# The gate's second product in single tiles among the first chunk's levels, and the later decays and the next chunk's entry in pieces

## What was changed

The eight gate tiles are called one at a time: `gate(0)` behind the first chunk's `first`, the others between its level products, 4 and 5 together. ScalarE evacuates each in the same places. Both engines now split weights only up to the gate's own last chunk ahead of the recurrence; the splits beyond it are done at the end of the first chunk's levels. On VectorE the identity addition of `first` becomes a function of its own, `with_identity`, which for the chunks after the first is called behind the evacuation of the third level; the later decays run as 2, 3 and 3 tiles behind the fourth level's first evacuation, its second, and the fifth level's.

```diff
--- before.py
+++ after.py
@@ -822,7 +822,9 @@
             mixed("g1b", 5, ("rk_g1_2", 0), 1, 32, parts=False)
             bonus(KT - 2)
             bonus(KT - 1)
-            for k in range(KT):
+
+            def gate(k):
+
                 b = opened()
                 if k == 0:
                     pe.wait_ge(s_gpl, 2)
@@ -1025,6 +1027,8 @@
             tokens("tk", 0, kT)
             tokens("tb", 0, aT)
             first(0)
+            gate(0)
+
             def centred(c):
 
                 t0, n = W0[c], WS[c]
@@ -1055,6 +1059,8 @@
                 if c > 1:
                     from_state(c - 1)
                     centred(c - 2)
+                if c == 0:
+                    gate(1)
                 doubled(c, 0)
                 if old:
                     fill(c - 1)
@@ -1075,20 +1081,31 @@
                     gram("kr", c + 1, kT)
                 if c == NW - 2:
                     bonuses(1)
+                if c == 0:
+                    gate(2)
                 doubled(c, 2)
                 if new:
                     tokens("tb", c + 1, aT)
                 if c > 1:
                     varied(c - 2)
+                if c == 0:
+                    gate(3)
                 off_diagonal(c, 3)
                 if c > 1:
                     keep(c - 1)
                 if c == NW - 2:
                     bonuses(2)
+                if c == 0:
+                    gate(4)
+                    gate(5)
                 doubled(c, 3)
                 if old:
                     result(c - 1)
+                if c == 0:
+                    gate(6)
                 off_diagonal(c, 4)
+                if c == 0:
+                    gate(7)
                 if new:
                     first(c + 1)
                 if c == NW - 2:
@@ -1638,8 +1655,9 @@
             act.activation(GP.at(0, T2)[0], gl[:, 0:T2], ACT.Copy).then_inc(s_gph, 1)
             act.wait_ge(*taken["g1b"])
             act.activation(GP.at(T2, T2)[0], gl[:, T2:2 * T2], ACT.Copy).then_inc(s_gph, 1)
-            for k in range(KT):
-                ahead(("gb", k))
+            upper(last_chunk["gb", KT - 1])
+
+            def gate(k):
                 act.wait_ge(s_mm, done["gb", k])
                 took(("gb", k), act.activation(gT[:, k, :], psum_of("gb", k)[:, 0:T2], ACT.Copy))
 
@@ -1754,18 +1777,29 @@
                     gains(2)
                 if c > 1:
                     varied(c - 2)
+                if c == 0:
+                    gate(3)
                 off_diagonal(c, 3)
+                if c == 0:
+                    gate(4)
+                    gate(5)
                 doubled(c, 3)
                 if not new:
                     gains(3)
                 if old:
                     added(c - 1)
+                if c == 0:
+                    gate(6)
                 off_diagonal(c, 4)
+                if c == 0:
+                    gate(7)
                 if new:
                     first(c + 1)
                 if old:
                     result(c - 1)
                 doubled(c, 4)
+                if c == 0:
+                    ahead(("gb", KT - 1))
             centred(NW - 2)
             updates(NW - 1)
             varied(NW - 2)
@@ -2368,7 +2402,7 @@
             dve.wait_ge(s_mm, done["bonus", KT - 1])
             dve.wait_ge(s_zp, 2)
             took("bonus", dve.tensor_copy(bon[0:16, :], psum_of("bonus")[0:16, 0:T2]))
-            ahead(("gb", KT - 1))
+            lower(last_chunk["gb", KT - 1])
 
 
             def every(ap, w=KT):
@@ -2379,6 +2413,8 @@
                 n = WS[c]
                 kept = v3(con(2, "before", 128), 2)[:, :, 0:n].unsqueeze(1).to_broadcast([P, 4, 2, n])
                 dve.wait_ge(s_mm, done[name, c])
+                if name == "br" and c == 2:
+                    dve.wait_ge(s_mm, done["gb", KT - 1])
                 if name == "kr" and c >= 2:
                     dve.wait_ge(s_mm, done["fill", c - 2])
                 elif c >= 3:
@@ -2388,6 +2424,8 @@
                                                           v3(psum_of(name, c, hf), 4)[:, :, 0:2 * n].rearrange("p q (a t) -> p q a t", a=2),
                                                           kept, ALU.mult))
 
+            entered = {}
+
             def first(c):
                 n = WS[c]
                 d = EE[:, :, 0:n]
@@ -2396,8 +2434,12 @@
                 if c:
                     dve.wait_ge(s_mm, done["d0", c - 1])
                 dve.tensor_tensor(by_half(d), GB[c % 3][:, :, :, 0:n], every_pair(con(2, "l1", n)), ALU.mult).then_inc(s_vec, own.one())
-                dve.wait_ge(s_vec, own.n)
-                dve.tensor_tensor(d, d, every(id2[:, 0:n]), ALU.add).then_inc(s_e, 1)
+                entered[c] = own.n
+
+            def with_identity(c):
+                d = EE[:, :, 0:WS[c]]
+                dve.wait_ge(s_vec, entered[c])
+                dve.tensor_tensor(d, d, every(id2[:, 0:WS[c]]), ALU.add).then_inc(s_e, 1)
 
             def off_diagonal(c, l):
 
@@ -2472,6 +2514,7 @@
 
             gram("br", GB[0], 0)
             first(0)
+            with_identity(0)
             gram("kr", GK[0], 0)
             for c in range(NW):
                 new, old = c + 1 < NW, c > 0
@@ -2502,18 +2545,24 @@
                     biased(3)
                 if c == NW - 2:
                     bonuses(1)
-                if c == 0:
-                    for k in range(4):
-                        decayed(k, 1, s_fd)
                 doubled(c, 2)
+                if new:
+                    with_identity(c + 1)
                 off_diagonal(c, 3)
                 if c == NW - 2:
                     bonuses(2)
                 if c == 0:
-                    for k in range(4, KT):
+                    for k in range(2):
                         decayed(k, 1, s_fd)
                 doubled(c, 3)
+                if c == 0:
+                    for k in range(2, 5):
+                        decayed(k, 1, s_fd)
                 off_diagonal(c, 4)
+                if c == 0:
+                    for k in range(5, KT):
+                        decayed(k, 1, s_fd)
+                    ahead(("gb", KT - 1))
                 if c == NW - 2:
                     bonuses(3)
                 if old:
```

## What the kernel has to compute

```python
def wkv7_scan(r, w, k, v, a, b):
    def step(S, inp):
        r_t, w_t, k_t, v_t, a_t, b_t = inp
        sa = jnp.einsum("bhij,bhj->bhi", S, a_t)
        S = S * w_t[:, :, None, :] + sa[..., None] * b_t[:, :, None, :] + v_t[..., None] * k_t[:, :, None, :]
        y = jnp.einsum("bhij,bhj->bhi", S, r_t)
        return S, y
    ...

def rwkv7_time_mix(...):
    ...
    g = jax.nn.sigmoid(xg @ g1) @ g2
    ...
    decay = jnp.exp(-jnp.exp(w_log.astype(jnp.float32)))
    ...
    y = wkv7_scan(rh, decay.reshape(B, T, H, N), kh, vh, -kk, kk * ah)
    ...
    return ((yn + bonus) * g) @ w_o
```

## Baseline

| | |
|---|---|
| median of 3 runs | 1654.56 us (1651.6 to 1656.79) |
| profiled execution | 1655.76 us, span 1653.7 us |
| mean granted TensorE clock | 0.966 of full |
| busy share | PE 93%, PEld 88%, DVE 67%, ACT 50%, POOL 20% |
| chain that ended last | PE 78%, DVE 12%, issue 5%, ACT 3% |
| chain's largest lines | PE L499 76%, DVE w_lo L1909 2% |

### One profiled run, no edit

The page is one execution under the profiler, slowest core; times in us unless marked ns, Lnnn a source line. Parts: engine busy times, 40 slices in busy tenths (PEclk is TensorE's granted clock), DMA queues, the critical chain, the costliest instruction groups (busy, mean ns, idle before and its releaser), DMA issues.

```text
span 1653.7 us, 35624 instructions
## 1 busy us (share of the span) xinstructions
PE 1532.2 (93%) x14631; PEld 1456.5 (88%) x14631; DVE 1100.0 (67%) x1628; ACT 830.1 (50%) x1436; POOL 325.3 (20%) x349
## 2 busy tenths in 40 slices
PE   7878999999999968997987999999999997799998
PEld 7775899999999967876766999999999995599998
DVE  6966577657766477875567766557665579576753
ACT  5566644555444447743444544444444454664542
POOL 0603211112111132443201111111111141021100
PEclk9898899999999989999997999999999998899999
DMA  7540355564555523330002555555555541055553
GB/s 247 173 148 3 115 190 181 179 202 152 182 176 176 178 98 115 128 115 3 4 4 89 167 179 176 181 163 171 177 179 173 173 137 65 28 185 187 188 181 126
DMA packets 67697, 235.33 MB, mean 142 GB/s; under 512 B 8272, under 2 KB 11472, under 8 KB 67536
## 3 DMA queue, kind: packets, MB, share of 16 engines
q1 hardware_dynamic: 66096, 231.31, 43.0%
q10 hardware_dynamic: 1440, 1.76, 0.4%
HBM read 230.94 MB, written 1.05 MB: 140 GB/s over the span
## 4 chain that ended last, share of the span: by engine, by line
PE 78%; DVE 12%; issue 5%; ACT 3%; POOL 1%; DMA 0%; DVEq 0%; ACTq 0%; POOLq 0%
PE ps L499 76%; DVE w_lo L1909 2%; PE ps L507 1%; DVE rs L2439 1%; DVE cacc L2035 1%; DVE xraw L2283 1%; PE ps L896 1%; POOL sq L2839 0%; DVE scr L2642 0%; DVE ZZ L2407 0%; ACT sR L1449 0%; DVE sR L2138 0%; ACT w_hi L1288 0%; DVE hn L2271 0%; DVE sR L2143 0%
## 5 line engine op out<-in xcount | busy, mean ns | idle before, releaser
L1909 DVE TENSOR_TENSOR w_lo<-w_raw,w_hi 128x1024 fp32r<-128x1024 f32 x434 | 602.8, 1393 | 79.3 <-ACT w_hi L1288 79.2
L1288 ACT ACTIVATE w_hi<-w_raw 128x1024 fp32r<-128x1024 f32 x434 | 455.8, 1051 | 190.7 <-PE ps L499 182.9
L499 PE MATMUL ps<-x_hi,w_hi 128*128 128x272 f32 (+1 forms) x1800 | 521.8, 290 | 12.1 <-DVE w_lo L1909 11.9
L499 PE MATMUL ps<-x_hi,w_lo 128*128 128x272 f32 (+1 forms) x1800 | 518.2, 288 | 0.0
L499 PE MATMUL ps<-x_lo,w_hi 128*128 128x272 f32 (+1 forms) x1800 | 516.9, 287 | 0.0
L499 PEld LDWEIGHTS ps<-x_hi,w_hi 128*128 128x128 f32 x1800 | 343.1, 191 | 16.9 <-DVE w_lo L1909 12.6
L499 PEld LDWEIGHTS ps<-x_hi,w_lo 128*128 128x128 f32 x1800 | 343.0, 191 | 0.0
L499 PEld LDWEIGHTS ps<-x_lo,w_hi 128*128 128x128 f32 x1800 | 342.6, 190 | 0.3
L499 PE MATMUL ps<-f_prod_hi,w_lo 128*128 128x272 f32 (+1 forms) x880 | 251.0, 285 | 0.0
L499 PE MATMUL ps<-f_prod_hi,w_hi 128*128 128x272 f32 (+1 forms) x880 | 250.7, 285 | 0.0
L499 PE MATMUL ps<-f_prod_lo,w_hi 128*128 128x272 f32 (+1 forms) x880 | 250.2, 284 | 0.0
(11 more groups left out here) (390 smaller groups left out, 2248.5 us busy)
## 6 DMA issues: line engine op xcount, KB each, us to landing
w_raw<-w_dram SPq DMA_DIRECT2D x434, 512.0 KB, 3.4
h<-x_dram SPq DMA_DIRECT2D x4, 256.0 KB, 5.6
out_dram<-h SPq DMA_DIRECT2D x1, 1024.0 KB, 4.7
cs<-consts_dram SPq DMA_DIRECT2D x1, 704.0 KB, 7.4
cs<-consts_dram ACTq DMA_DIRECT2D x1, 552.5 KB, 3.4
cs<-consts_dram SPq DMA_DIRECT2D x1, 436.0 KB, 9.6
cs<-consts_dram SPq DMA_DIRECT2D x1, 400.0 KB, 3.1
Xc<-kcT ACTq DMA_DIRECT2D x2, 128.0 KB, 5.3
```

The costliest lines, as they stand in the source:

```text
L499: return pe.matmul(o, lhsT, rhs, start=start, stop=stop)
L1288: act.activation(hi_at(n), raw_at(n), ACT.Copy).then_inc(s_hi, 1)
L1909: dve.tensor_tensor(lo_at(n), raw_at(n), hi_at(n).bitcast(F32), ALU.subtract).then_inc(s_lo, 1)
```

## Forecast, written ahead of the run

TensorE was taken to bound the stretch ahead of the first chunk, VectorE to end the longest waits inside it. 6.8 + 1.9 + 2 - 0.8 - 1, about 9 us less, gave 1645.6 us, range 1641 to 1650.

## Timing with the edit

The edit hardly moved the run time (-0.29%).

| | before | with the change |
|---|---|---|
| median | 1656.31 us (1651.6 to 1661.0, 20 runs) | 1651.97 us (1646.53 to 1656.26, 20 runs) |
| ratio, 95% interval | | 0.9971 (0.9963 to 0.9979) |
| profiled execution, span | 1655.76 us, 1653.7 us | 1652.84 us, 1650.8 us |
| chain: PE, DVE, issue, ACT | 78%, 12%, 5%, 3% | 82%, 9%, 5%, 2% |
| mean granted clock | 0.966 | 0.960 |

The time lies 2 us above the range given. The kernel before is at 1656.31 us over 20 runs, where the forecast started from 1654.56 us over three: 9 us less would be 1647.3 us by the longer count, still inside the range. A second measurement of the same two kernels gave 1652.06 us against 1657.3.

What follows compares the result with a forecast made beforehand.

Steps and rivals of the forecast that it cites:

- the changes within 0.3%: For the whole kernel's time: a result within 0.3% of the time before, given a chance of 0.12.
- The gate tiles leave the stretch ahead of the gram, 6.8 us: Ahead of the first gram: with all eight gate tiles moved away, the gram starts about 6.8 us earlier.
- They fit among the first chunk's levels, with 1.9 us gained by the fifth: First chunk: seven tiles taken in, yet the fifth level starts about 1.9 us earlier relative to the shifted start.
- The weight splits delay the second chunk by about 1 us: Behind the first chunk's last decays: two splits on VectorE delay the second chunk's first evacuation by about 1 us.
- With fewer waits it probably stays high, worth up to 2 us: After the first chunk's fifth level: TensorE's clock stays high, up to 2 us, of which the eighth tile takes 0.8.
- the later chunks at next to nothing: Later chunks: next to no gain or loss, as their identity add only changes one gap for another of the same size.

Runs made afterwards that it cites:

- VectorE's part alone: The kernel before with only the identity add and the decays in the new places, gate tiles and weight splits as before: 1653.62 us against 1656.63, ratio 0.9980.

## Afterwards

### Why the prediction was half right

The forecast was 9 us, by a sum of five terms; measured were 4.3 us (ratio 0.9971, 0.9963 to 0.9979), and 5.2 in a second measurement. The direction was right, the size was not: 0.29% falls among the changes within 0.3%, which had been given a chance of 0.12.

- **The gate tiles leave the stretch ahead of the gram, 6.8 us: right.** From the bonus matmuls to the gram it took 7.89 us before and 1.02 after, and this is the same in every kernel that moved the tiles.
- **They fit among the first chunk's levels, with 1.9 us gained by the fifth: right.** The fifth level's turn comes 8.63 us earlier, 1.76 more than the first shift, with the waits of 1.47, 1.49 and 1.89 us gone. With VectorE's decays and identity add in their old places it came 6.79 us earlier, so the reordering is worth all of it.
- **The weight splits delay the second chunk by about 1 us: right in size.** TensorE's first wait in it is 2.05 us instead of 1.00, and the gain falls from 10.17 to 9.42. The second of VectorE's two subtractions waited 0.52 us for ScalarE's rounding, a part of the splits that the forecast left out.
- **"With fewer waits it probably stays high, worth up to 2 us", and the later chunks at next to nothing: the step that failed.** At that place, behind the first chunk's fifth level, it was right: 129 matmuls took 3.78 us, the eighth gate tile among them, where 128 had taken 4.77. But the term was booked as a net gain for the whole, and the low clock came back in the second and the fourth chunk. Directly behind the 2.05 us wait the granted clock was 0.55 over 3 us, and the groups ran at 1.2 GHz: 1.57 and 1.96 us for what takes 1.05 and 1.08 at 2.4 GHz, 1.4 us lost. In the fourth chunk, behind a wait of 1.80 us, it was 0.72 over 6 us, where the kernel before ran at full speed behind a wait of 1.63: 1.8 us lost, 0.2 of them in the longer wait. The gaps did stay about the same size there, as forecast, but not the clock. So 10.17 - 0.75 - 1.4 - 1.8, with 0.5 us won between and behind them, leaves 6.7 us at the output projection. Both stretches were there in both profiles of this kernel.
- **Behind the recurrence the sum had no term: 1.7 us lost.** Of them 1.2 are in 24 of the attention's transposes, which took 5.29 us instead of 4.09, at a granted clock of 0.76 instead of 0.89 over 12 us. 6.7 - 1.7 is 5.0 us, the shortening of the two profiled executions from the bonus matmuls to the end; the medians have 4.3 and 5.2.

**The main cause of the shortfall is the lower clock, some 3 us in two stretches of the recurrence; the first of them stands behind a wait that the splits' place lengthened.** Two runs bear on it. With both weight splits moved forward, ScalarE's part ahead of the recurrence and VectorE's ahead of and into the first chunk's first levels, the wait was 1.01 us, no chunk's levels saw the lower clock, and the kernel took 1648.43 against 1656.63 us (ratio 0.9945, 0.9929 to 0.9961): 8.2 us, nearly the forecast. With the splits left late and three useless matmuls put into TensorE's first wait of the second, fourth and fifth chunks, both low stretches vanished too and the output projection came 3.4 us earlier in the profile; the kernel took 1650.25 against 1656.63 us (0.9938 to 0.9966), an interval that overlaps the change's. The second run moves nothing but TensorE's idle time, so in its one profile the clock alone is worth about 3 us. The splits' place alone explains little: with only the gate tiles and the splits moved, and VectorE's order as before, the late splits brought no low clock behind their wait, and moving them early changed nothing in the medians (6.6 against 6.8 us gained).

The Trainium skill, page "TensorE: Matmul & The Clock Gate", section "What's actually happening", has the gate set by how busy TensorE has been recently. The traces agree as far as they go: with the wait filled the clock stayed high. But the wait's length does not settle it, since with the gate tiles alone a wait of the same 2.05 us was followed by groups at full speed (1.05 and 1.08 us).

The rival that VectorE's reordering is worth nothing once gate tiles fill its waits seemed borne out by the times: with the gate tiles alone it was 1649.85 us against 1656.63 (0.9945 to 0.9975), no slower than the whole change. The traces speak against it. Up to the second chunk the reordering gains 1.9 us (10.17 against 8.30). With the splits early in both it is still 1.4 us ahead at the fourth chunk's start (10.47 against 9.10); behind that the comparison says nothing, as only the kernel without it had a low stretch there. In the change as it is, the clock's loss of some 3 us is larger than the reordering's gain.

Two things stay open. Why the fourth chunk, some 50 us behind the splits, falls to the lower clock in some kernels and not in others. It did in the four profiles where TensorE's first wait there was 1.80 or 1.81 us (the change twice, VectorE's part alone, the gate tiles alone with early splits), and in none where it was 1.63 us or less; but in the fifth chunk a wait of 1.84 us, there in seven profiles, brought it in one, and no run varied these waits alone. And why 24 of the attention's transposes lose 1.2 us, most of what is lost there: from the output projection to the end it took 771.2 to 771.9 us in all six profiles with moved gate tiles and 769.5 and 769.9 in the two without, though no instruction there differs. Eight profiles can't tell a rule from a coincidence of alignment.

### What to carry to other kernels

Where a chain has TensorE waiting one or two us at a time, as here, a stretch at the lower clock that a change removes is not yet won: look for the next wait that can bring it on, and count the term only if that wait goes too. Work that is swept along with a move (here two weight splits) needs a place of its own, chosen by the idle time of the engines that do it. When the change moves less time than a few low-clock stretches cost, lay the two traces side by side from a common instruction near the change: by the medians alone VectorE's reordering looked worthless here.

### What was not expected of the hardware

Two splits of the same shape took very different times on VectorE, depending on GpSimd. In the kernel with both splits moved ahead of and into the first chunk's first levels (timeline):

```profile
733.30 7.29 POOL L2953 TENSOR_TENSOR LT<-GB,cs 128x440 f32<-128x440 f32 x5 [6.98 <-DVE GB L2423]
...
736.30 2.19 DVE L1943 TENSOR_TENSOR w_lo<-w_raw,w_hi 128x1024 fp32r<-128x1024 f32 x1
...
740.46 1.22 DVE L1943 TENSOR_TENSOR w_lo<-w_raw,w_hi 128x1024 fp32r<-128x1024 f32 x1
```

The first ran within GpSimd's five maskings (the products that write `LT`) and took 2.19 us, the second while GpSimd was mostly idle and took 1.22. GpSimd's five took 7.29 us here and 6.31 in the changed kernel without that split beside them. The Trainium skill, page "GPSIMD Engine Reference", section "1. Specifications", says that GpSimd shares its SBUF interfaces with VectorE and that VectorE instructions with two SBUF inputs contend for them; the split has two, and both engines' longer times agree.
